# A two-layer transformer trunk with experts: filler matmuls at the start and in the router, one weight split moved ahead of the last branch, lambda terms moved to the input projections, branches of the program turned round

**Profiler page.** The page is one execution under the profiler, slowest core; times in us unless marked ns, Lnnn a source line. Parts: engine busy times, 40 slices in busy tenths (PEclk is TensorE's granted clock), DMA queues, the critical chain, the costliest instruction groups (busy, mean ns, idle before and its releaser), DMA issues.

```text
span 1542.0 us, 22613 instructions
## 1 busy us (share of the span) xinstructions
PE 1504.6 (98%) x8572; PEld 1275.1 (83%) x8572; DVE 1278.3 (83%) x1423; ACT 1097.3 (71%) x1315; POOL 16.4 (1%) x34
## 2 busy tenths in 40 slices
PE   7999999999999999899999999999999999999997
PEld 7999979999899997688777888777888677888675
DVE  5887765454677967798999988999988999989897
ACT  5685453333458563687889977889877889878895
POOL 4000000000000000000000000000000000000000
PEclk9999999999999999899999999999999999999999
DMA  9544355555354451699999999999999999999993
GB/s 278 191 164 172 130 195 188 191 190 183 146 186 143 166 186 46 280 420 421 410 415 416 421 418 348 375 393 413 421 407 347 383 393 422 421 388 345 385 407 139
DMA packets 64872, 460.48 MB, mean 299 GB/s; under 512 B 7434, under 2 KB 7670, under 8 KB 9462
## 3 DMA queue, kind: packets, MB, share of 16 engines
q1 hardware_dynamic: 63878, 457.22, 75.3%
q0 software_dynamic: 832, 1.74, 0.8%
q10 hardware_dynamic: 48, 0.02, 0.0%
HBM read 457.89 MB, written 1.05 MB: 298 GB/s over the span
## 4 chain that ended last, share of the span: by engine, by line
PE 78%; DVE 14%; ACT 5%; issue 1%; DMA 1%; DVEq 0%; ACTq 0%
PE bank L1073 9%; PE bank L1077 9%; PE bank L1074 9%; PE bank L778 9%; PE bank L779 9%; PE bank L780 9%; DVE w_lo L615 8%; PE bank L1026 7%; PE bank L1029 6%; PE bank L1113 2%; PE bank L1105 2%; PE bank L1038 2%; ACT w_hi L543 1%; DVE w_lo L551 1%; PE bank L1133 1%
## 5 line engine op out<-in xcount | busy, mean ns | idle before, releaser
L615 DVE TENSOR_TENSOR w_lo<-arena,w_hi 128x1024 fp32r<-128x1024 f32 x527 | 619.8, 1226 | 42.4 <-ACT w_hi L609 37.0
L609 ACT ACTIVATE w_hi<-arena 128x1024 fp32r<-128x1024 f32 x527 | 534.3, 1054 | 82.7 <-PE bank L1077 64.1
L551 DVE TENSOR_TENSOR w_lo<-ring,w_hi 128x2048 fp32r<-128x2048 f32 x94 | 214.9, 2290 | 130.8 <-ACT w_hi L543 129.7
L778 PE MATMUL bank<-h_hi,w_hi 128*128 128x256 f32 x992 | 283.3, 286 | 2.1 <-DVE h_lo L1637 1.7
L779 PE MATMUL bank<-h_lo,w_hi 128*128 128x256 f32 x992 | 280.6, 283 | 0.0
L780 PE MATMUL bank<-h_hi,w_lo 128*128 128x256 f32 x992 | 280.6, 283 | 0.0
L543 ACT ACTIVATE w_hi<-ring 128x2048 fp32r<-128x2048 f32 x94 | 179.7, 1914 | 106.3 <-PE bank L780 79.6
L778 PEld LDWEIGHTS bank<-h_hi,w_hi 128*128 128x128 f32 x992 | 190.2, 192 | 4.5 <-issue 2.9
L779 PEld LDWEIGHTS bank<-h_lo,w_hi 128*128 128x128 f32 x992 | 190.3, 192 | 0.5
L780 PEld LDWEIGHTS bank<-h_hi,w_lo 128*128 128x128 f32 x992 | 190.2, 192 | 0.0
L1073 PE MATMUL bank<-w_hi,h_hi 128*128 128x512 f32 x448 | 176.9, 395 | 0.0
(11 more groups left out here) (301 smaller groups left out, 2208.1 us busy)
## 6 DMA issues: line engine op xcount, KB each, us to landing
arena<-in_moe_w SPq DMA_DIRECT2D x270, 1024.0 KB, 8.9
ring<-in_moe_w SPq DMA_DIRECT2D x66, 1024.0 KB, 9.1
ring<-in_ffn_w SPq DMA_DIRECT2D x33, 1024.0 KB, 4.8
ring<-in_w_gate SPq DMA_DIRECT2D x32, 1024.0 KB, 4.8
ring<-in_w_in SPq DMA_DIRECT2D x15, 1024.0 KB, 5.2
ring<-in_w_branch SPq DMA_DIRECT2D x8, 1024.0 KB, 4.8
ring<-in_w_out SPq DMA_DIRECT2D x8, 1024.0 KB, 4.8
x_tok<-in_x SPq DMA_DIRECT2D x2, 512.0 KB, 4.1
```

What stands on the lines that cost most here:

```text
L551: nc.vector.tensor_tensor(w_lo[:, m % LO, :], raw, w_hi[:, m % HI, :].bitcast(F32), ALU.subtract)\
L609: nc.scalar.activation(half_hi[:, r % AHEAD, :], raw_of(n)[:, HALF * (m % 2):HALF * (m % 2) + HALF], ACT.Copy)\
L615: eng.tensor_tensor(half_lo[:, r % AHEAD, :], raw_of(m // 2)[:, HALF * (m % 2):HALF * (m % 2) + HALF], half_hi[:, r % AHEAD, :].bitcast(F3 ...
L778: pe.matmul(out_, a[0], b[0], start=start, stop=False)
```

**Starting point.**

| | before |
|---|---|
| time, median of 3 runs | 1543.94 us (1543.74 to 1544.7) |
| time of the profiled execution | 1543.74 us |
| its span | 1542.0 us |
| PE busy | 1504.6 us (98%) |
| DVE busy | 1278.3 us (83%) |
| ACT busy | 1097.3 us (71%) |
| chain that ended last | PE 78%, DVE 14%, ACT 5% |
| DMA | 460.48 MB, mean 299 GB/s |

**Computes.**

```python
for l in range(2):                       # x is 256 tokens x 1024, float32
    h = rmsnorm(x, norm1_g[l])
    proj = h @ w_in[l]                   # 1024 x 2048: eight units of 256 columns
    ya, yb = pool_mixer(proj), diff_attention(proj)   # yb uses lambda, from exp of sums of lam_q * lam_k
    yc, yd = conv_module(proj), spatial_gating(proj)
    br = einsum('bsic,icd->bsid', stack(ya, yb, yc, yd), w_branch[l])
    gates = sigmoid(h @ w_gate[l] + b_gate[l])
    merged = sum(gates * br, axis=2)
    x = x + merged @ w_out[l]
    h2 = rmsnorm(x, norm2_g[l])
    if l == 0: x = x + (silu(h2 @ w1) * (h2 @ w3)) @ w2        # 2816 wide
    else:      x = x + top-2-of-8 experts, each 3584 wide, chosen by h2 @ router
```

**Modification.** Six edits, in the order of the diff. `keep_busy(n)` issues n matmuls of 512 columns whose result nobody reads, 8 between the turned logits and the choice and 6 behind the counts; seven transposes are put ahead of the first norm's transposes. The gather of the first expert moves from ahead of the program's branch into the path taken, and on all three engines the two paths change places: `all_tokens` now stands first and `gathered_experts` under Else. The dummy Sqrt that loads ScalarE's table ahead of the norm of layer 1 moves from the end of the dense layer into the norm, and the limit of the split ahead there is named differently. The lambda terms of layer 0 (six small VectorE operations, one Exp, two more VectorE operations) move from gate units 3 to 5 into the input projections. VectorE splits the weights of output unit 1 ahead of the last branch's sums, no longer behind them, and in the output projection a weight's low part comes ahead of the activation's.

```diff
@@ -919,6 +919,12 @@
                 transposes(("ybT", l), [(bank_of(("ybT", l))[:, T * c + P * t:T * c + P * t + P],
                                          flat[:, BR * t + P * c:BR * t + P * c + P]) for c in range(CT) for t in range(TT)])
 
+            def keep_busy(n):
+
+                wait_drained(pe, ("y", ("out", L - 1), 3))
+                for _ in range(n):
+                    pe.matmul(bank[3][:, :], h_hi[:, 0, 0:P], h_lo[:, 0:2, :].rearrange("p k t -> p (k t)"), start=True, stop=True)
+
             def hooks(l, g):
 
                 if g == 0:
@@ -959,6 +965,8 @@
             pe.wait_ge(ident_set, 1)
             pe.wait_ge(gains_loaded, 16 * 2)
             transposes("gains", [(bank_of("gains")[:, 2 * KT * l:2 * KT * l + 2 * KT], gain_rows[:, l, :]) for l in range(L)])
+            for _ in range(7):
+                pe.transpose(bank_of(("n1", 0, 3))[:, 0:P], ident, ident)
             for l in range(L):
                 norm_transposes(l, "n1")
                 for i, w in enumerate(IN_ORDER):
@@ -1004,6 +1012,7 @@
             pe.wait_ge(lgT_ready, 1)
             transposes("turned", [(bank_of("turned")[:, E * t:E * t + E], lgT[:, P * t:P * t + P]) for t in range(TT)])
 
+            keep_busy(8)
             pe.wait_ge(chosen_ready, 1)
             pe.wait_ge(const_loaded, 16)
             pe.wait_ge(ones_set, 1)
@@ -1016,6 +1025,7 @@
             pe.matmul(spot[:, 0:E], tri, chosen[:, 0, now], start=True, stop=True)
             pe.matmul(spot[:, E:2 * E], tri, chosen[:, 1, now], start=True, stop=False)
             signals(pe.matmul(spot[:, E:2 * E], ones[:, :], chosen[:, 0, now], start=False, stop=True), ready, "places")
+            keep_busy(6)
 
             def half_few(m, outs, first, final):
@@ -1151,6 +1161,8 @@
                     last.then_inc(last_summed, 1)
 
             def gathered_experts():
+                for c in range(2):
+                    gather(0, c, 5 + 2 * c)
                 for i in range(STEPS + 1):
                     e, s = divmod(i, S_MOE)
                     if i < STEPS:
@@ -1232,12 +1244,10 @@
             pe.wait_ge(fold_set, 1)
             pe.wait_ge(eye_set, 1)
             most_tokens = pe.value_load(most_i[0:1, 0:1])
-            for c in range(2):
-                gather(0, c, 5 + 2 * c)
-            with pe.If(most_tokens < CAP + 1):
+            with pe.If(most_tokens > CAP):
+                all_tokens()
+            with pe.Else():
                 gathered_experts()
-            with pe.Else():
-                all_tokens()
 
 
         @block.scalar
...
@@ -1279,8 +1289,7 @@
                 if n > 0:
                     hi_until(m)
 
-                if n != 2:
-                    step(fn(rms0[:, 0:1], eps[:, :], ACT.Sqrt))
+                step(fn(rms0[:, 0:1], eps[:, :], ACT.Sqrt))
                 for t in range(TT):
                     if n == 0:
                         act_e.wait_ge(x_loaded[t], 16)
@@ -1335,9 +1344,6 @@
                         last = fn(sc[:, m, :], sc[:, m, :], ACT.Exp, scale=SCALE, bias=nmax[:, qb, m:m + 1],
                                   accum_out=esum[:, qb, m:m + 1])
                     last.then_inc(exp_ready, 1)
-                if g == 4 and l == 0:
-                    act_e.wait_ge(lam_summed, 1)
-                    fn(lame[:, :, :], lams[:, :, :], ACT.Exp).then_inc(lam_exped, 1)
                 if g == 7:
                     for b in range(3):
                         copy_out(("aT", l, b), aT[:, 4 * b:4 * b + 4, :])
@@ -1370,8 +1376,7 @@
                                 act_e.wait_ge(act_ready, s - 1)
                             signals(fn(sil[:, s % 2, :], bank_of(ukey)[:, :], ACT.Silu), drained, ukey)
                         if w == "w2" and s == nsteps:
-                            step(fn(rms0[:, 0:1], eps[:, :], ACT.Sqrt))
-                            hi_until(plan.split[plan.index[ukey]] + 1)
+                            hi_until(plan.split[plan.index[ukey]] + HI - 1)
                         else:
                             after(ukey)
@@ -1422,6 +1427,9 @@
                     elif w == "pa":
                         copy_out(key, w1s[:, :, PPAD:PPAD + T])
                     elif w == "cg":
+                        if l == 0:
+                            act_e.wait_ge(lam_summed, 1)
+                            fn(lame[:, :, :], lams[:, :, :], ACT.Exp).then_inc(lam_exped, 1)
                         copy_out(key, sig[:, :, :], ACT.Sigmoid)
                     elif w == "dv":
                         wait_ready(act_e, key)
@@ -1844,6 +1852,9 @@
                 lo_until(at(("in", l, "cg")))
                 if l == 0:
                     dve.wait_ge(attn_loaded, 16 * ATTN)
+                    for j in range(L):
+                        step(ts(subg[:, j, :], subg[:, j, :], 1.0 - lam_init[j], None, ALU.mult))
+                    lam_sums()
                     dve.wait_ge(const_loaded, 16)
                     dve.wait_ge(pads_zero, 1)
                 rope_scale(l)
@@ -1858,6 +1869,12 @@
                 wait_drained(dve, ("cg", l))
                 signals(tt(u_pad[:, :, PAD:PAD + T], bank_of(("ca", l))[:, :].rearrange("p (c t) -> p c t", c=CT), sig[:, :, :], ALU.mult),
                         drained, ("ca", l))
+                if l == 0:
+                    dve.wait_ge(lam_exped, 1)
+                    for j in range(L):
+                        last = stt(out=neglam[:, j:j + 1], in0=lame[:, j, 1:2], scalar=-lam_init[j], in1=lame[:, j, 0:1],
+                                   op0=ALU.add, op1=ALU.subtract)
+                    step(last)
                 lo_until(at(("gate", l, 0)))
                 wait_drained(dve, ("ca", l))
                 wait_drained(dve, ("par", l))
@@ -1881,16 +1898,6 @@
                     if g == 4:
                         gate_positions(l)
                         conv(l, 3)
-                    if g == 3 and l == 0:
-                        for j in range(L):
-                            step(ts(subg[:, j, :], subg[:, j, :], 1.0 - lam_init[j], None, ALU.mult))
-                        lam_sums()
-                    if g == 5 and l == 0:
-                        dve.wait_ge(lam_exped, 1)
-                        for j in range(L):
-                            last = stt(out=neglam[:, j:j + 1], in0=lame[:, j, 1:2], scalar=-lam_init[j], in1=lame[:, j, 0:1],
-                                       op0=ALU.add, op1=ALU.subtract)
-                        step(last)
                     if g == 5:
                         combine(l, 1)
                     if g == 6:
@@ -1915,7 +1922,7 @@
                 for n, i in enumerate(BR_ORDER):
                     if n >= 1 and n + 1 < NGATE:
                         y_lo(l, n + 1)
-                    lo_until(min(at(("branch", l, i)) + LO_AHEAD, at(("branch", l, BR_ORDER[-1]))))
+                    lo_until(min(at(("branch", l, i)) + LO_AHEAD, at(("branch", l, BR_ORDER[-1])) + int(n == 3)))
                     for q in range(4):
                         key = ("br", l, i, q)
                         wait_ready(dve, key)
@@ -1932,8 +1939,8 @@
                             else:
                                 step(ins)
                 for u in range(1, 4):
+                    lo_until(at(("out", l, u)))
                     m_lo(l, u)
-                    lo_until(at(("out", l, u)))
                 if l == 0:
                     lo_until(at(("h1", "dense", 0)))
                 else:
```

More of the change, by code:

```diff
@@ L1573, in _ @@
             most_tokens = act_e.value_load(most_i[0:1, 0:1])
-            with act_e.If(most_tokens < CAP + 1):
+            with act_e.If(most_tokens > CAP):
+                all_tokens()
+            with act_e.Else():
                 gathered_experts()
-            with act_e.Else():
-                all_tokens()
         @block.vector
@@ L2164, in _ @@
             most_tokens = dve.value_load(most_i[0:1, 0:1])
-            with dve.If(most_tokens < CAP + 1):
+            with dve.If(most_tokens > CAP):
+                all_tokens()
+            with dve.Else():
                 gathered_experts()
-            with dve.Else():
-                all_tokens()
 _INS = ['x', 'norm1_g', 'w_in', 'w_gate', 'b_gate', 'w_branch', 'w_out', 'pool_w', 'pool_scale', 'attn_qn_g', 'attn_kn_g',
```

**Effect.** The kernel now needs 0.75% more time.

| | before | changed |
|---|---|---|
| time, median | 1543.97 us (1543.74 to 1544.7) | 1555.07 us (1553.55 to 1558.85) |
| ratio to before | | 1.0075 (95% interval 1.0056 to 1.0093) |
| span of the profiled execution | 1542.0 us | 1554.6 us |
| PE busy | 1504.6 us | 1509.8 us |

What follows compares the result with a forecast made beforehand. TensorE sets the pace, but in three places its next matmul hangs on VectorE's order. 4.4 − 0.3 + 1.2 − 1.2 = +4.1 us; with some give-back in the output projection 1547.7 us, range 1544.2 to 1550.5.

Steps and rivals of the forecast that it cites:

- The delay at the output projection: Output projection, both layers: the split ahead of the last branch's first bank starts TensorE's first unit about 2.2 us later; +4.4 us.
- the unit was taken to last 7.13 us as before: Output projection: TensorE's first unit, 7.13 us, was given a later start and no other change.
- some give-back: Output projection: part of the delay would come back, the reason given for saying 1547.7 us; no separate size.
- the earlier ring slot and the new order of low parts: Output projection: these two were to save perhaps 0.3 us.
- The lambda terms: Layer 0: six small operations at some 0.2 us each now precede the split that TensorE's unit waits for; +1.2 us.
- The router: Gather: fillers holding 2.4 GHz end it about 3 us sooner, but the first expert weights bind next; −1.2 us.
- ScalarE's wait at 640.68 us: Router: ScalarE waits for a DMA whose start the change leaves alone, so the first expert weights limit the gain.
- the jump of the turned branches: Router: the turned branches cost a jump that the wait for pick (3.35 us) mostly hides; +0.
- The seven transposes at the start: Ahead of the first norm's transposes: the seven fit into a wait; +0.
- The moved Sqrt: Moving the Sqrt changes no order; +0.

**Why the prediction had the direction right and the size wrong.**

The forecast was 1547.7 us, slower by 3.8 us, with a range to 1550.5; the kernel took 1555.07 us, slower by 11.1. Two causes make most of it. VectorE's weight split ahead of the last branch's sums is the larger: with VectorE's order of the branch stage and the output projection put back in the changed kernel, the ratio to before fell from 1.0075 (1.0056 to 1.0093) to 1.0035 (1.0020 to 1.0049), about 6 us. The second is the jump: with the two paths turned round, TensorE has to jump over the long path that is not taken. In the kernel before, with only the gather and the paths moved, it cost nothing in sum (1.0005, within noise) where 25 of the gather's 32 matmuls followed the jump at once, and 0.37% where 21 transposes that are never executed, put into the path not taken, left only 4 of them there: 5 us between two kernels that execute the same instructions. In the changed kernel it was 4 as well, and the way from the experts' counts to their first matmul grew by 6.6 us.

- **The delay at the output projection, +4.4 us forecast, was right as a delay.** The split takes 2.29 us, VectorE is back to back there, and TensorE's float32 unit waited 2.66 us instead of 0.46 in both layers. Nothing in the output projection gave it back, though some give-back was forecast: behind layer 0's the lag had grown by the 1.7 us of the next point. The 0.3 us that I credited to the earlier ring slot and the new order of low parts did not show.
- **The step that failed there: the unit was taken to last 7.13 us as before.** In the profiled execution it took 8.83 us in both layers, with the granted clock at 0.70 and 0.62 on average over the four microseconds around its start, a mix of 2.4 and 1.2 GHz, after the idle of 2.66 us. That is +1.7 us a layer. Of the four kernels profiled with this idle, two had the slow unit in both layers (8.83 and 8.83, 8.83 and 8.74 us) and two took 7.13 us in both; in the six with an idle of 0.45 to 0.60 us it was 7.13 us all twelve times. This suggests that the longer idle opens the way to the lower clock there; whether it came differed between executions. With the place of the split as the only edit the times ran from 1545.4 to 1557.1 us, with a mean clock from 0.995 to 0.986, where the kernel before kept to 1540.2 to 1544.9 us in 21 executions beside it. Two of those executions were 13 to 14 us above the kernel before, more than the 7.8 us of the delay and the two slow units; where the rest of them lies is open. Chance also paid once: at the start of layer 1 the kernel before ran at 0.50 from about 410 to 416 us, the changed one at 1.00, and the lag fell by 2.0 us in this profile.
- **The lambda terms, +1.2 us forecast, cost 2.0 us.** The step that failed is the size of two of the six operations. TensorE's wait rose from 0.35 to 2.38 us, and VectorE spent 2.17 us on the six. The four multiplications and sums took the 0.2 us each that was assumed; the two scalings took 0.56 and 0.63 us where they had taken 0.19 each at their old place. At the new place GpSimd's selects run at the same time. In an execution in which the selects were over before (33.91 to 35.13 us against a start at 37.20), the two took 0.41 us together and the six 1.36 us, near the forecast; in the three with an overlap the two took 1.22 to 1.23 us. The Trainium skill, "SBUF — State Buffer", section "SBUF: two separate sides", says that a pair of ports is locked between a GpSimd operation and a VectorE operation that is in a two-port mode or has two SBUF inputs: whichever starts first keeps it for the whole instruction, and the other stands still. The rows agree in that the scalings grew (0.56 and 0.63 us against 0.19) and the selects too (2.80 us together against 1.22 before); which mode the scalings ran in, no row shows.
- **The router, −1.2 us forecast, came out at +6.6 us.** From the counts of the experts to the first expert matmul it was 11.43 us before and 18.03 changed. The fillers did their part: the clock stayed at 1.00 up to the gather, and with gather and paths put back the stretch was 10.32 us, 1.1 us shorter than before. A wait of 1.25 us for the first expert weights took the rest of the gain, as argued, though the row that the forecast rested on, ScalarE's wait at 640.68 us, belongs to a later weight. The step that failed was to put the jump of the turned branches at nothing because the wait for `pick` hides it. The first idle after the jump, 4 to 4.5 us in every trace with a jump, was mostly hidden: the gather began 6.72 us behind the counts, against 5.31 before. Behind it TensorE had instructions for only 4 matmuls, then waited 5.25 us for the next, with the clock at 0.50 from 639.5 us on, so that the other 28 took 5.58 us. With gather and paths put back alone the kernel took 1551.59 us, a ratio of 1.0062 (1.0043 to 1.0080): that time by itself does not separate it from the changed kernel, the traces and the two kernels with padding do.
- **What sets that second idle is where the jump lands.** The second run of matmuls began 5.7 to 6.0 us after the first in four traces (in the changed kernel 638.77 to 644.74 us), whether 4 or 25 matmuls filled the time. The 14 fillers and 7 transposes put 21 matmuls ahead of the landing place, and 25 − 21 is 4. Padding that is never executed did the same: 21 transposes in the dead path turned 25 into 4 and 0.27 us of idle into 4.79 (ratio 1.0005 to 1.0037), and six more in the changed kernel gave one unbroken run of 32 and no second idle. So instructions that are never executed are enough to make the second idle or to remove it. Where TensorE jumps, the profile has one packet of instructions of 16 KB 2.4 to 2.8 us ahead of the first matmul and a second one 5.6 to 6.4 us behind the first packet, 2.3 to 2.7 us ahead of the second run; where it does not jump there is none in the gather. That these packets are TensorE's instructions is read from these times, the profile does not name their engine; why the second comes so late is open. The Trainium skill, "Runtime: NRT & Kernel Launch", section "Instruction fetch mechanics", says that instructions come in blocks of 16 KiB (256 instructions) by the engine's own DMA queue and that a taken branch to outside the window stalls until its block is fetched. The rows agree with the stall and with the packets' size; how many instructions are in one was not counted here.
- **The end of the program gave 2.05 us back, which was not counted.** From the last group of matmuls to the end it was 8.93 us before and 6.88 changed. In the five kernels profiled with the path taken laid out first it was 8.45 to 8.93 us, in the five with it last 6.86 to 6.91 us. With it first, two packets of instructions arrive behind the last group (at 1534.9 and 1538.6 us in the kernel before), with it last none: the path taken no longer jumps over the other at its end.
- **The seven transposes at the start, +0 forecast:** they did not fit into the wait, which was 1.16 us long, while they held TensorE for 1.60 us (5.48 to 7.08 us). The norm's transposes started 0.24 us later (7.08 against 6.84 us) with no idle ahead of them, and the first projection matmul 0.75 us later. No run took the seven alone, so their share of the 0.75 stays open.
- **The moved Sqrt** did nothing that the trace shows, as argued: it ran at the same place in ScalarE's order, its table load 6.23 us later than before (408.61 against 402.38 us), which is TensorE's lag there.

The sum over the profiled executions: 0.75 at the start, 1.8 for lambda (2.56 less 0.75; the wait grew by 2.0, but 0.2 us had come back on the way), 3.7 for layer 0's output projection (6.23 less 2.56: the delay and the slow unit), 0.2 from there to layer 1's (its delay of 2.2 less 2.0 of clock), 1.6 for the slow unit there (8.04 less 6.43), 6.6 in the router, −2.05 at the end: 12.6 us, the distance of the spans. What stays open is how often the clock falls at the output projection and what sets it: with the place of the split alone the ratio was 1.0061 (1.0039 to 1.0082), with nine fillers in the idle as well 1.0042 (1.0026 to 1.0059), and these overlap.

**What to carry to other kernels.**

When a producer runs back to back ahead of a consumer's start, any work moved ahead of it is paid in full at that start (2.2 us a layer here), and the longer idle can be paid again in TensorE's clock; look for slack behind the start instead. A jump over a long dead path is not one cost: its first wait can be hidden behind other waits, but a second one depends on where the target falls in the instruction stream, so that unrelated instructions, even ones never executed, moved this kernel by 5 us. Where an "issue" idle stands inside a run of ready matmuls, look for packets of instructions just ahead of its end. Before moving small vector operations, see what GpSimd does at the new place.

**What the runs showed of the hardware.**

- After the jump over the path not taken TensorE stood idle for 3.95 to 4.47 us, then ran 4, 25 or all 32 matmuls of the gather; where it had only 4 or 25, the next began 5.7 to 6.0 us after the first.
- With each jump two packets of instructions of 16 KB show in the profile, at the gather 5.6 to 6.4 us apart.
- Between the last group of matmuls and the end lay 8.45 to 8.93 us with the path taken laid out first, 6.86 to 6.91 us with it last.
- Two VectorE scalings of 128x64 took 1.22 us while GpSimd's selects ran and 0.41 us without.
- After an idle of 2.66 us the same 16 float32 matmuls took 7.13 us in four places and 8.74 to 8.83 us in four; after 0.45 to 0.60 us they took 7.13 us in all twelve.
- The same instructions with the same idle ran at either clock in different executions: the second eight of the norm's transposes of layer 1, after an idle of 0.34 us, took 1.50 us in the profile of the kernel before and 1.09 us in that of the kernel before with paths turned and padding, which executes the same up to there.
